# Modulation sums taken 1024 columns at a time and spread beside the first mixer, with other PSUM banks for turned rows

## The diff under test

Modulation pieces are loaded and summed two at a time: one row block of 128 x 1024 for each quarter in place of two blocks of 128 x 512, so that each quarter takes one instruction. The first mixer's 24 modulation quarters are placed by a list: 17 beside projection quarters 3 to 25, and seven beside the quarters of the output projection. The opening splits one weight quarter before `hT` and the others between its pieces, and gets filler matmuls (`keep_busy`). The turned rows go to PSUM banks that the first quarters of the next stage do not write (the dense stage swaps the banks of gate and up), and the wait for two turned pieces ahead of the first quarter becomes a wait for one. Three gate rows of layer 1 are summed after step 3 of the second mixer instead of before it.

```diff
-ADA_BESIDE = [(n, q) for n in (4, 5, 7, 8, 6, 9) for q in range(4)]
-ADA_STEPS = {4: (3, 8), 5: (7, 12)}
-LATE_ADA = [(0, 10), (0, 11)] + [(1, n) for n in range(12)]
+ADA_BESIDE = [(n, k) for n in (4, 6, 8) for k in range(8)]
+ADA_AT = [3, 4, 5, 6, 7, 8, 9, 10, 11, 12, 13, 15, 17, 19, 21, 23, 25, 28, 30, 32, 35, 35, 35, 35]
...
+def ada_beside(s):
+    return [tile for tile, at in zip(ADA_BESIDE, ADA_AT) if at == s]
...
+ADA_STEPS = {4: (8, 12), 5: (10, 14)}
+LATE_ADA = [(0, 10)] + [(1, n) for n in range(0, 12, 2)]
...
-LATE_AFTER = [4 + n * (PASS_Q - 9) // (4 * len(LATE_ADA)) for n in range(4 * len(LATE_ADA))]
+LATE_AFTER = [4 + n * (PASS_Q - 9) // (8 * len(LATE_ADA)) for n in range(8 * len(LATE_ADA))]
 def late_quarters(t):
-    return [(LATE_ADA[n // 4], n % 4) for n, at in enumerate(LATE_AFTER) if at == t]
+    return [(LATE_ADA[n // 8], n % 8) for n, at in enumerate(LATE_AFTER) if at == t]
...
-LATE_ROWS_1 = [(4, 4, 0, 1, 3), (5, 5, 0, 1, 4), (10, 6, 2, 3, 5), (11, 6, 2, 3, 10)]
+LATE_ROWS_1 = [(4, 4, 0, 1, 6), (5, 5, 0, 1, 7), (10, 6, 2, 3, 8), (11, 6, 2, 3, 12)]
...
-    for n in range(4):
-        for q in range(4):
-            yield ("ada", 0, n), q
+    for n in (0, 2):
+        for k in range(8):
+            yield ("ada", 0, n), k
...
-            if l == 0 and 0 <= s - AHEAD < len(ADA_BESIDE):
-                n, q = ADA_BESIDE[s - AHEAD]
-                yield ("ada", 0, n), q
+            if l == 0:
+                for n, k in ada_beside(s):
+                    yield ("ada", 0, n), k
...
-        for n, q in OUT_FIRST + OUT_LAST:
+        for i, (n, q) in enumerate(OUT_FIRST + OUT_LAST):
             yield ("out", l, n), q
+            if l == 0:
+                for n, k in ada_beside(28 + i):
+                    yield ("ada", 0, n), k
...
+        ada_at = {0: part(4096, D), 2: part(6144, D), 4: part(6144, D), 6: grow[:, 1, :], 8: grow[:, 2, :]}
+        acc1 = part(0, 2 * len(LATE_ADA), NC)
...
-                return ada_w[l].rearrange("(k p) n -> p k n", p=P)[:, 2 * q:2 * q + 2, n * NC:(n + 1) * NC]
+                return ada_w[l, q * P:(q + 1) * P, n * NC:(n + 2) * NC]
...
-        FRONT, SIDES = (0, 1, 2, 3), (0, 1, 6, 7)
+        FIRST_TURNED, SIDES, NEXT_TURNED = (2, 3, 6, 7), (0, 1, 6, 7), (4, 5, 2, 3)
...
             def gate_bank(self, b):
-                return b if self.blocks == 2 else 0
+                return 2 + b if self.blocks == 2 else 0
             def up_bank(self, b):
-                return 2 + b if self.blocks == 2 else 1
+                return b if self.blocks == 2 else 1
             def turn_bank(self, b):
-                return 2 + b if self.blocks == 2 else 7
+                return b if self.blocks == 2 else 7
...
-            ahead(("in", 0, 0))
-            split_turned(lambda k: modA[:, 0, k:k + 1], lambda k: modcol[:, k:k + 1], FRONT, ("ada_taken", 4))
+            plan_quarter(("in", 0, 0), 0)
+            split_turned(lambda k: modA[:, 0, k:k + 1], lambda k: modcol[:, k:k + 1], FIRST_TURNED, ("ada_taken", 4),
+                         lambda b: plan_quarter(("in", 0, 0), b + 1) if b < AHEAD - 1 else None)
...
-            def split_turned():
...
                 for b in range(4):
                     turns[0] += 1
                     dve.wait_ge(sem("hT_hi_done"), turns[0])
                     nc.vector.tensor_tensor(hT_lo[:, 2 * b:2 * b + 2, :], htmp[:, b % 2, :].rearrange("p (k n) -> p k n", k=2),
                                             hT_hi[:, 2 * b:2 * b + 2, :], ALU.subtract).then_inc(sem("hT_lo_done"), 1)
+                    if beside is not None:
+                        beside(b)
...
-            def ada_sum(l, n, q):
-                acc = ada_acc(l, n)
-                r = RAW_AT[("ada", l, n), q]
+            def ada_sum(l, n, k):
+                acc = part(LATE_PLACE[l, n] * NC, D) if (l, n) in LATE_ADA else ada_at[n]
+                r = RAW_AT[("ada", l, n), k]
                 dve.wait_ge(sem(f"raw_loaded{r % RAW}"), 16 * (r // RAW + 1))
-                v = raw_slot(r, False)
-                for j in range(2):
-                    k = 2 * q + j
-                    if k == 0:
-                        ins = nc.vector.tensor_scalar(acc, v[:, j, :], cact[:, k:k + 1], None, ALU.mult)
-                    else:
-                        ins = nc.vector.scalar_tensor_tensor(acc, v[:, j, :], cact[:, k:k + 1], acc, ALU.mult, ALU.add)
-                    if j == 0:
-                        after(ins)
+                v = raw_slot(r, True)
+                if k == 0:
+                    ins = nc.vector.tensor_scalar(acc, v, cact[:, k:k + 1], None, ALU.mult)
+                else:
+                    ins = nc.vector.scalar_tensor_tensor(acc, v, cact[:, k:k + 1], acc, ALU.mult, ALU.add)
                 ins.then_inc(sem("raw_used"), 1)
                 dve.wait_ge(sem("raw_used"), r + 1)
...
+                def out_quarter(i):
+                    n, q = (OUT_FIRST + OUT_LAST)[i]
+                    plan_quarter(("out", l, n), q)
+                    if l == 0:
+                        for tile in ada_beside(28 + i):
+                            ada_sum(0, *tile)
...
+                out_quarter(0)
                 mlstm_weights(l, 0)
                 mlstm_weights(l, 1)
-                plan_quarter(("out", l, OUT_FIRST[1][0]), OUT_FIRST[1][1])
+                out_quarter(1)
...
-                for n, q in OUT_LAST[1:3]:
-                    plan_quarter(("out", l, n), q)
+                out_quarter(5)
+                out_quarter(6)
                 split_mixed(l, 1, MLSTM_TURNED)
-                plan_quarter(("out", l, OUT_LAST[3][0]), OUT_LAST[3][1])
...
-            for n in range(4):
-                for q in range(4):
-                    ada_sum(0, n, q)
+            for n in (0, 2):
+                for k in range(8):
+                    ada_sum(0, n, k)
+                    if (n, k) == (0, 1):
+                        relative_bias()
+                        lambda_sums()
                 if n == 0:
-                    relative_bias()
-                    lambda_sums()
                     for i in range(NT):
...
             mod_columns(0, 0, 4, 5)
             mod_scale(0, 0).then_inc(sem("ada_taken"), 4)
-            ahead(("in", 0, 0))
-            split_turned()
+            plan_quarter(("in", 0, 0), 0)
+            split_turned(lambda b: plan_quarter(("in", 0, 0), b + 1) if b < AHEAD - 1 else None)
...
-            late_row(1, 0, 10, 0, 1, 0)
-            late_row(2, 0, 11, 1, 1, 0)
+            late_row(1, 0, 10, 2, 1, 0)
+            late_row(2, 0, 11, 3, 1, 0)
...
-            mod_columns(1, 0, 4, 4)
-            mod_columns(1, 6, 4, 4)
+            mod_columns(1, 0, 4, 0)
+            mod_columns(1, 6, 4, 0)
...
             def split_ready(q=3):
-                pe.wait_ge(sem("hT_lo_done"), turned[0] - 3 + max(q, 1))
+                pe.wait_ge(sem("hT_lo_done"), turned[0] - 3 + q)
...
                 if s == 3:
                     small_rows(l, PS[0:2 * H, 7, 0:S])
+                    if l == 1:
+                        late_rows(2, [(1, piece, bank) for piece, bank, *_ in LATE_ROWS_1[:3]])
...
-                elif s == 6:
+                elif s == 8:
                     pe.wait_ge(sem("late_rows_taken"), 5)
                     late_rows(5, [(1, LATE_ROWS_1[3][0], LATE_ROWS_1[3][1])])
...
-            turn("xn_ready", (1, 2), FRONT)
+            pe.wait_ge(sem("bias_rows_copied"), 1)
+            turn("xn_ready", (1, 2), FIRST_TURNED)
             pe.wait_ge(sem("rows_loaded"), 16 * 6)
-            pe.wait_ge(sem("bias_rows_copied"), 1)
...
-            for n in range(4):
+            for n in (0, 1):
                 ada_reduce(n).then_inc(sem("ada_summed"), 1)
+            for k in (4, 5, 6):
+                pe.wait_ge(sem("raw_used"), RAW_AT[("ada", 0, 2), k] + 1)
+                keep_busy(1, 0)
+            for n in (2, 3):
+                ada_reduce(n).then_inc(sem("ada_summed"), 1)
+            keep_busy(3, 0)
             mixer(0)
...
+            late_rows(0, ((0, 10, 2), (0, 11, 3)))
             for i in range(NT):
                 for q in range(PASS_Q - 4, PASS_Q):
                     hidden_quarter(dense, q, i)
-            pe.wait_ge(sem("raw_used"), RAW_AT[("ada", *LATE_ADA[-1]), 3] + 1)
-            pe.wait_ge(sem("x_added"), 3)
+            pe.wait_ge(sem("raw_used"), RAW_AT[("ada", *LATE_ADA[-1]), 7] + 1)
             for n in (0, 1, 2, 3, 6, 7, 8, 9):
-                ins = columns(acc1[:, LATE_PLACE[1, n], :], PS[:, 4, 4 * n:4 * n + 4])
+                ins = columns(acc1[:, LATE_PLACE[1, n], :], PS[:, 0, 4 * n:4 * n + 4])
             ins.then_inc(sem("late_cols_summed"), 1)
-            turn("xn_ready", (5, 6), FRONT)
+            turn("xn_ready", (5, 6), NEXT_TURNED)
             pe.wait_ge(sem("late_cols_taken"), 1)
-            late_rows(2, [(1, piece, bank) for piece, bank, *_ in LATE_ROWS_1[:3]])
             mixer(1)
             small_rows(2, PS[0:NE, 4, 0:S])
```

(63 more changed lines are left out.)

## The program it belongs to

```python
for i in range(DEPTH):                                # DEPTH = 2, x is (1, 256, 1024), all float32
    mod = silu(c) @ ada_w[i] + ada_b[i]               # (1, 6144): 12 pieces of 512 columns
    sh1, sc1, g1, sh2, sc2, g2 = split(mod, 6)
    h = rmsnorm(x, norm_g[i, 0]) * (1 + sc1) + sh1
    proj = h @ w_in[i]                                # (256, 3592): 7 pieces of 512, and 8 gate columns
    aq, ak, av, mq, mk, mv, mo, mi, mf = split(proj)
    a = diff_attention(aq, ak, av, lam, bias)         # 4 heads, causal, headwise rmsnorm
    m = sigmoid(mo) * mlstm(silu(conv(mq, mk)), mv, mi, mf)
    y = concat(a, rmsnorm(m)) @ w_out[i]
    x = x + g1 * rmsnorm(y, norm_g[i, 1])
    h = rmsnorm(x, norm_g[i, 2]) * (1 + sc2) + sh2
    y = swiglu(h, w1, w3, w2) if i == 0 else top2_of_8_experts(h)   # hidden width 3584
    x = x + g2 * rmsnorm(y, norm_g[i, 3])
```

## Baseline

| | us |
|---|---|
| median of 3 executions (lowest, highest) | 1594.56 (1592.69, 1596.37) |
| profiled execution, its own time | 1590.21 |
| profiled execution, span | 1588.4 |
| TensorE busy | 1509.0 (95%) |
| VectorE busy | 1354.2 (85%) |
| ScalarE busy | 1112.9 (70%) |
| DMA, mean over the span | 319 GB/s |

### Profiler output for the unedited kernel

One profiled execution on the slowest core, in us unless ns is written; L12 is line 12 of the kernel. 1 busy time (PEld: TensorE's weight loads), 2 busy tenths in 40 slices (PEclk: granted clock), 3 DMA queues, 4 the chain that ended last, 5 costly groups with the idle time before them and its releaser, 6 DMA issues.

```text
span 1588.4 us, 22932 instructions
## 1 busy us (share of the span) xinstructions
PE 1509.0 (95%) x7319; PEld 1254.3 (79%) x7319; DVE 1354.2 (85%) x1586; ACT 1112.9 (70%) x1394; POOL 36.3 (2%) x47
## 2 busy tenths in 40 slices
PE   3888999999999997999999999999999999999997
PEld 2776777888788875888888888888888888888885
DVE  6898677888766756989989989999999999999997
ACT  3555554444445746888888888888888888888875
POOL 1000000000000001000000000000000000000100
PEclk8899999999989999999999999999999999999998
DMA  9986398999825435999999999999999999999990
GB/s 347 383 292 205 116 319 292 330 332 326 294 81 175 144 107 192 346 396 393 396 397 380 394 377 367 397 378 369 396 375 370 396 377 370 396 358 376 398 377 28
DMA packets 226595, 506.00 MB, mean 319 GB/s; under 512 B 16962, under 2 KB 17220, under 8 KB 226532
## 3 DMA queue, kind: packets, MB, share of 16 engines
q1 hardware_dynamic: 219360, 485.55, 84.7%
q0 software_dynamic: 4224, 13.75, 2.4%
q10 hardware_dynamic: 2948, 5.90, 1.0%
HBM read 498.05 MB, written 7.09 MB: 318 GB/s over the span
## 4 chain that ended last, share of the span: by engine, by line
PE 85%; DVE 10%; ACT 2%; issue 1%; DMA 1%; SPq 0%; DVEq 0%; ACTq 0%
PE PS L1569 27%; PE PS L1571 26%; PE PS L1570 26%; PE PS L1574 3%; DVE w_lo L967 3%; PE PS L1893 2%; DVE area L1027 1%; DVE grow L1027 1%; DMA raw<-in_ada_w 1%; DVE area L1069 1%; ACT xn L573 1%; ACT w_hi L553 1%; PE PS L1959 0%; ACT area L623 0%; DVE area L1186 0%
## 5 line engine op out<-in xcount | busy, mean ns | idle before, releaser
L967 DVE TENSOR_TENSOR w_lo<-raw,w_hi 128x1024 fp32r<-128x1024 f32 x604 | 722.0, 1222 | 114.4 <-ACT w_hi L553 96.5
L553 ACT ACTIVATE w_hi<-raw 128x1024 fp32r<-128x1024 f32 x604 | 629.9, 1058 | 237.6 <-PE PS L1571 230.8
L1569 PE MATMUL PS<-w_hi,hT_hi 128*128 128x512 f32 x1280 | 505.6, 395 | 16.0 <-DVE area L1069 8.1
L1570 PE MATMUL PS<-w_lo,hT_hi 128*128 128x512 f32 x1280 | 500.4, 391 | 0.0
L1571 PE MATMUL PS<-w_hi,hT_lo 128*128 128x512 f32 x1280 | 500.4, 391 | 0.0
L1569 PEld LDWEIGHTS PS<-w_hi,hT_hi 128*128 128x128 f32 x1280 | 241.3, 189 | 69.4 <-issue 10.5
L967 DVE TENSOR_TENSOR w_lo<-area,w_hi 128x1024 fp32r<-128x1024 f32 x224 | 266.5, 1221 | 22.3 <-ACT w_hi L553 17.4
L1571 PEld LDWEIGHTS PS<-w_hi,hT_lo 128*128 128x128 f32 x1280 | 241.6, 189 | 51.0
L1570 PEld LDWEIGHTS PS<-w_lo,hT_hi 128*128 128x128 f32 x1280 | 241.8, 189 | 49.0 <-issue 0.2
L553 ACT ACTIVATE w_hi<-area 128x1024 fp32r<-128x1024 f32 x224 | 233.2, 1060 | 32.7 <-PE PS L1571 32.4
L1569 PE MATMUL PS<-w_hi,sT_hi 128*128 128x512 f32 x560 | 223.1, 398 | 0.9 <-DVE sT_lo L1294 0.9
(11 more groups left out here) (236 smaller groups left out, 1007.0 us busy)
## 6 DMA issues: line engine op xcount, KB each, us to landing
raw<-in_moe_w SPq DMA_DIRECT2D x448, 512.0 KB, 6.2
area<-in_moe_w SPq DMA_DIRECT2D x224, 512.0 KB, 6.0
raw<-in_ada_w SPq DMA_DIRECT2D x96, 512.0 KB, 5.8
raw<-in_ffn_w SPq DMA_DIRECT2D x84, 512.0 KB, 5.2
raw<-in_w_in SPq DMA_DIRECT2D x56, 512.0 KB, 5.2
raw<-in_w_out SPq DMA_DIRECT2D x16, 512.0 KB, 3.5
ye_rows_dram<-area ACTq DMA_DIRECT2D x8, 512.0 KB, 6.7
grow<-in_ada_b POOLq DMA_DIRECT2D x4, 512.0 KB, 7.1
```

The lines of the kernel that those rows point to most:

```text
L553: nc.scalar.activation(w_hi[:, w % SPLIT, :], src, ACT.Copy).then_inc(sem("hi_ready"), 1)
L967: nc.vector.tensor_tensor(w_lo[:, w % SPLIT, :], src, w_hi[:, w % SPLIT, :], ALU.subtract).then_inc(sem("raw_used"), 1)
L1569: nc.tensor.matmul(dst, a_hi, b_hi, start=start, stop=False, skip_group_check=True)
L1570: nc.tensor.matmul(dst, a_hi, b_lo, start=False, stop=False, skip_group_check=True)
```

## Measured

About level: a run takes 0.36% less time than it did.

| | before | after |
|---|---|---|
| median (lowest, highest), 11 executions each | 1593.95 (1591.33, 1596.37) us | 1588.36 (1583.21, 1591.50) us |
| ratio after to before, 95% interval | | 0.9964 (0.9951 to 0.9977) |
| profiled execution, its time and span | 1590.21, 1588.4 us | 1590.77, 1588.9 us |
| TensorE, VectorE busy | 1509.0, 1354.2 us | 1524.7, 1333.9 us |

The change makes the kernel faster by 5.6 us (0.36%); 14 us were forecast, from the median of three of 1594.56 us. The two traces hide even that, because the one of before is quicker than all 11 executions and the one of after among its slowest. A second trace of each kernel (1591.26 us before, 1583.21 us after), taken on another chip, is therefore used beside the first.

What follows compares the result with a forecast made beforehand. VectorE was taken to set the pace in the opening and first mixer, TensorE in the dense stage. Opening -6 us, first mixer -8 us and hand-over 0 gave -14 us: 1580.5 us, between 1572 and 1589.

Steps and rivals of the forecast that it cites:

- the hand-over to the second mixer at zero: Start of second mixer: waiting for one turned piece gives 1 us, moved gate rows cost up to 2.6 us, partly hidden; together 0.
- The earlier start: Where the second mixer begins: waiting for one turned piece instead of two gives 1 us.
- wide pieces save 0.25 us a quarter: Modulation sums: one 1024-wide multiply-add takes 1.25 us against 1.5 us for two 512-wide ones, 0.25 us less per quarter.
- Opening and first mixer, -14 us in sum,: Opening 6 us less and first mixer 8 us less; with the hand-over at 0 this is the whole forecast gain.
- 6 forecast: Opening: sixteen quarters 4 us less, chain to the first projection matmul about 3 us less, second piece and fillers 1 us more.
- 8 forecast: First mixer: 8 us taken as gain, since TensorE becomes the limit before all the VectorE saving is gained.
- about 14: First mixer: about 14 us less VectorE work, from seven of 24 quarters moved behind the projections and seventeen shortened.
- I expect most to hide: Output projection of the first mixer: the seven moved modulation sums (9 us) fall there, and most should hide.
- The dense stage: Dense stage: bound by TensorE, so its 56 shorter sums bring nothing.

## Review

### Why the prediction was wrong

The kernel got faster, as forecast, but by 5.6 us and not by 14 us. The time of 1588.4 us lies in the range of 1572 to 1589 us by 0.6 us only.

Below, the "lead" is how much earlier the changed kernel reaches the same event than the first trace of the kernel before. The event is the end of VectorE's subtraction for a given weight quarter; the experts leave the lead as it is.

- **The step that failed** is the one that put the hand-over to the second mixer at zero ("waiting for one turned piece instead of two gives 1 us; the gate rows moved into it cost up to 2.6 us, partly hidden"). This is the main cause of the shortfall that was found. With that hand-over alone put back to its old form the kernel took 1582.2 us instead of 1588.4; by the ratios to the kernel before, 4.6 us less, give or take 3.5 us. In the traces the second mixer takes 44.0 us from its first projection matmul to VectorE's subtraction for its 16th weight quarter with the old hand-over (three traces), and 49.7 us with the new one (both traces of the changed kernel). The 2.6 us of matmuls were not hidden at all. They had been hidden before, in TensorE's wait for the activations, and the change moved them into a full row. Two costs were not in the sum: VectorE took the gate rows ahead of the gate bias, which left TensorE idle for 1.55 us, and behind this gap the granted clock was 0.60 for 4.3 us, about 1.5 us lost. The earlier start, forecast at 1 us, was 1.4 us against the kernel with the old hand-over put back, but two traces of the unchanged kernel before differ by 2.2 us at this place, so it is not shown.
- **A loss that no step named** stands at the very end: behind the last weight quarter of the experts the kernel before takes 17.8 us and the changed one 20.1 and 20.2 us. VectorE, on leaving its loop over the experts, is idle for 2.9 and 3.0 us instead of 0.68 us, with no wait that the profile shows. The three further kernels built from the changed one lose the same, and the kernel before with the new hand-over alone does not, so these 2.3 us come with some other part of the change. Which one, and why, is open.
- **The step that wide pieces save 0.25 us a quarter** held: 1279 ns against 2 x 749 ns, 0.22 us.
- **Opening and first mixer, -14 us in sum,** held nearly in the traces: the lead is 13.2 us at the end of the dense stage in the second trace of the changed kernel and 13.5 us with the hand-over put back, but 10.5 us in the first trace, which ran at half clock behind the first mixer. In the time it was less: with the opening, the wide pieces and the list kept and only the hand-over put back, the kernel stands at 0.9935 of the one before, 10.4 us less (7.5 to 13.2), with the 2.3 us at the end paid out of it. The first projection matmul came 5.5 and 6.1 us earlier (6 forecast), of which 3.6 and 4.2 us were left at the eighth quarter. The rest of the lead, about 9 us by the end of the dense stage where half clock did not take it, came in the first mixer (8 forecast). No run takes the parts of the opening (order of the splits, banks, fillers) from one another. By the prediction's own prices the first mixer's VectorE work falls by 14.75 us, not "about 14"; the sum did not use it.
- **"I expect most to hide", of the seven moved sums,** held for six: the stretches that hold them take 0.1 us longer than before. The one nearest to the chain behind the first mixer did not hide: with it moved away, TensorE's idle time there fell from 1.92 to 0.62 us, by the whole length of the sum.
- **The dense stage** brought nothing from its 56 shorter sums, as forecast: in the second trace the lead of 13.4 us at its start was 13.2 us at its end (9.4 and 10.5 us in the first).
- **What the sum lacked** was the clock as a term. Two traces of one and the same changed kernel differ by 7.6 us in span (1588.9 and 1581.3), 4.0 us of it up to the routing, most of that behind the first mixer, and 3.7 us in the routing; in both places TensorE ran at half clock in the slower one and at full clock in the other. The Trainium skill, "TensorE: Matmul & The Clock Gate", part 1, says that how many matmuls run slow differs between runs of one kernel; these traces agree, with 32 matmuls of the routing at 6.39 us in one and 3.85 us in the other.

The hand-over (4.6 us by the time) and the loss at the end (2.3 us) leave 1 to 2 us of the 8.4 us of shortfall, less than the interval of the measured gain. But the size of the first is not fixed: the hand-over put alone into the kernel before cost 0 to 2.9 us in the time and 6 to 8 us in the trace, and this difference is not explained. Both traces of the kernel before are about 4 us quicker than its median; where its slower executions lose, and how much of that is the clock, is open.

### What to carry to other kernels

Before work is moved off a hand-over, ask whether it stood in a wait: matmuls that fill a wait cost nothing there and their full length anywhere else. When small work of another engine moves too, look at what that engine does next for the first; a late operand of two tiny matmuls made the gap here. Compare two traces by one event that stands once for each tile, and take a second trace of each kernel before a difference of a few us is explained. Follow the events to the end of the span: here 2.3 us were lost behind the last tile.

### What the runs showed of the hardware

- A gap of 1.55 us on TensorE was followed by a lower granted clock (0.60 over 4.3 us) in the second trace of the changed kernel; where the small matmuls had no idle time before them, the clock over the same 4.3 us was 1.00. All four traces with this gap show half clock beginning 0.9 to 1.7 us behind it, and the four without it show none there.
- VectorE was idle for 0.68 us on leaving its loop over the experts in the three traces of the kernel before and of its variant, and for 2.9 to 3.2 us in the five traces of the changed kernel and its variants, at the same place of the program; in the last five the profile shows no wait there.
- The same 32 matmuls of one program took 3.85 us or 6.39 us from one execution to the next, with a granted clock of 1.00 or 0.51 around them; 11 executions of the changed kernel spread over 8.3 us (1583.2 to 1591.5).
- The record of the granted clock can start late: the second trace of before shows 1.00 from 46.5 to 52.6 us, but its projection matmuls of 256 columns follow each other at 0.21 us there, as in the first trace of before at its recorded half clock, against 0.12 us in the changed kernel. A clock of 1.00 in the first stretch of a trace is to be checked against the spacing of the matmuls.
